# First feed-forward's downs of a two-block transformer kernel: four groups of seven products in a pass instead of three

**Trace summary.** The page is one execution under the profiler, slowest core; times in us unless marked ns, Lnnn a source line. Parts: engine busy times, 40 slices in busy tenths (PEclk is TensorE's granted clock), DMA queues, the critical chain, the costliest instruction groups (busy, mean ns, idle before and its releaser), DMA issues.

```text
span 2460.6 us, 31669 instructions
## 1 busy us (share of the span) xinstructions
PE 2447.8 (99%) x12392; PEld 2073.7 (84%) x12392; DVE 1745.7 (71%) x2093; ACT 1319.1 (54%) x1678; POOL 66.8 (3%) x90
## 2 busy tenths in 40 slices
PE   9999999999999999999999999999999999999998
PEld 8888888888888888888888788888888888888887
DVE  5756767655678777787775457755678779788786
ACT  6444556444555655565555445444646546556453
POOL 0100100000000000000000000000000000000000
PEclk9999999999999999999999999999999999999999
DMA  9655565655555765567557565555564656756763
GB/s 328 207 192 171 166 166 175 226 184 188 190 188 171 247 198 188 188 204 240 182 193 249 156 204 167 163 171 178 164 207 172 220 190 205 222 166 235 217 210 130
DMA packets 256343, 480.98 MB, mean 195 GB/s; under 512 B 23600, under 2 KB 27184, under 8 KB 255584
## 3 DMA queue, kind: packets, MB, share of 16 engines
q1 hardware_dynamic: 251728, 470.98, 57.8%
q0 software_dynamic: 4352, 8.39, 1.9%
q10 hardware_dynamic: 144, 0.03, 0.0%
HBM read 468.85 MB, written 2.13 MB: 191 GB/s over the span
## 4 chain that ended last, share of the span: by engine, by line
PE 96%; DVE 3%; issue 1%; ACT 0%; DVEq 0%; POOLq 0%; ACTq 0%
PE psum L2364 21%; PE psum L2273 14%; PE psum L2275 14%; PE psum L2274 14%; PE psum L2372 11%; PE psum L2589 3%; PE psum L2591 3%; PE psum L2590 3%; PE psum L2608 2%; PE psum L2609 2%; PE psum L2610 2%; PE psum L2329 1%; DVE wl L1460 1%; DVE w_sum L1804 1%; PE psum L2334 1%
## 5 line engine op out<-in xcount | busy, mean ns | idle before, releaser
L1460 DVE TENSOR_TENSOR wl<-raw,wh 128x1024 fp32r<-128x1024 f32 x833 | 1015.1, 1225 | 630.5 <-ACT wh L907 624.7
L907 ACT ACTIVATE wh<-raw 128x1024 fp32r<-128x1024 f32 x833 | 873.5, 1058 | 770.8 <-PE psum L2275 319.5
L2273 PE MATMUL psum<-wh,ha 128*128 128x512 f32 x1248 | 499.5, 400 | 0.0
L2275 PE MATMUL psum<-wh,ha 128*128 128x512 f32 x1248 | 487.2, 390 | 0.0
L2274 PE MATMUL psum<-wl,ha 128*128 128x512 f32 x1248 | 486.7, 390 | 0.0
L2364 PE MATMUL psum<-ha,wh 128*128 128x512 f32 x1344 | 313.1, 390 | 0.0
L2364 PEld LDWEIGHTS psum<-ha,wh 128*128 128x128 f32 x1344 | 249.6, 188 | 50.1
L2275 PEld LDWEIGHTS psum<-wh,ha 128*128 128x128 f32 x1248 | 234.4, 188 | 50.6
L2273 PEld LDWEIGHTS psum<-wh,ha 128*128 128x128 f32 x1248 | 234.8, 188 | 47.6 <-issue 2.5
L2274 PEld LDWEIGHTS psum<-wl,ha 128*128 128x128 f32 x1248 | 235.0, 188 | 44.8
L2364 PE MATMUL psum<-hb,wh 128*128 128x512 f32 x896 | 209.1, 390 | 0.0
(11 more groups left out here) (347 smaller groups left out, 2859.9 us busy)
## 6 DMA issues: line engine op xcount, KB each, us to landing
raw<-in_w_up SPq DMA_DIRECT2D x152, 1024.0 KB, 5.1
raw<-in_w_in SPq DMA_DIRECT2D x116, 1024.0 KB, 5.1
raw<-in_w_down SPq DMA_DIRECT2D x108, 1024.0 KB, 5.1
raw<-in_w_out SPq DMA_DIRECT2D x32, 1024.0 KB, 5.0
raw<-in_w_branch_a SPq DMA_DIRECT2D x8, 1024.0 KB, 5.0
raw<-in_w_branch_b SPq DMA_DIRECT2D x8, 1024.0 KB, 5.0
x_rows<-conv POOLq DMA_DIRECT2D x8, 512.0 KB, 7.3
raw<-in_w_in SPq DMA_DIRECT2D x5, 512.0 KB, 7.6
```

Source lines behind the costliest of these rows:

```text
L907: act.activation(wh[q % SPLIT_SLOTS][:], src, ACT.Copy).then_inc(hi_done, 1)
L1460: dve.tensor_tensor(wl[q % SPLIT_SLOTS][:], src, wh[q % SPLIT_SLOTS][:].bitcast(F32), ALU.subtract).then_inc(lo_done, 1)
L2273: pe.matmul(acc, hi, wh[s][:, c, :], start=first and c == 0, stop=False)
L2275: ins = pe.matmul(acc, lo, wh[s][:, c, :], start=False, stop=last and c == 1)
```

**Timings so far.**

- runs: 2462.27, 2462.6, 2462.7 us, median 2462.6
- profiled execution, span of its core: 2460.6 us
- the profiled execution's own time: not listed apart from these runs; they lie 1.7 to 2.1 us above the span
- PE busy, DVE busy, ACT busy: 2447.8, 1745.7, 1319.1 us
- DMA: 480.98 MB, mean 195 GB/s
- the two downs that change: 773.51 to 856.47 and 1034.29 to 1117.24 us of the span
- the second feed-forward's first three downs: 1849.42, 2021.76 and 2194.07 us, 83.4 us each

**Task.**

```python
u = h2 @ w_up                         # 256 x 2048 @ 2048 x 11264
u = conv of three taps along the rows, per column, plus conv_b
gate, val = split(u)
x = x + (silu(gate) * val) @ w_down   # 256 x 5632 @ 5632 x 2048
```

**Patch.** In the first feed-forward's first two downs, pair 0's group 1 is done by seven products as well: `DOWN1_STEPS` has 44 steps, 16 plain and 28 products, in the order of the second feed-forward's list, except that the two plain steps (0, 6) and (0, 7) stand between the products k = 2 and k = 3 of group (0, 0), as steps 7 and 8, and not behind k = 6. The loads have the second feed-forward's order. The sums' beginning is counted from the product k = 3, the first that uses a sum: s = 3 for group (0, 0), where it was 5, and s = 11 for (0, 1). DVE's last sum of a group waits for the split of k = 3 as before, by its new index, and the first sum of (0, 1) waits for the split of the last product of (0, 0). The count of sums made before a step is taken from the ends of the groups. The copies out of PSUM and the staging move from s = 15, 16, 19, 39 and 40 to 20, 21, 22, 42 and 43.

```diff
-DOWN1_STEPS = [(0, 2), (0, 3), (0, 4), (0, 5), (1, 2), (1, 3), (0, 6), (0, 7)] + seven(0, 0)
-DOWN1_STEPS += [(1, 4), (1, 5), (1, 6), (1, 7)]
+DOWN1_STEPS = [(0, 4), (0, 5), (1, 4), (1, 5)] + seven(0, 0)[:3] + [(0, 6), (0, 7)] + seven(0, 0)[3:]
+DOWN1_STEPS += seven(0, 1) + [(1, 6), (1, 7)]
 DOWN1_STEPS += [(2, 4), (2, 5)] + seven(1, 0) + [(2, 6), (2, 7), (3, 4), (3, 5)] + seven(1, 1) + [(3, 6), (3, 7)]
-DOWN1_LOADS = [(0, 1), (0, 2), (1, 1), (0, 3), (0, 0), (1, 0), (1, 2), (1, 3),
+DOWN1_LOADS = [(0, 2), (1, 2), (0, 0), (1, 0), (0, 3), (0, 1), (1, 1), (1, 3),
                (2, 2), (2, 0), (3, 0), (2, 3), (3, 2), (2, 1), (3, 1), (3, 3)]
+DOWN1_PAIRS_END = [DOWN1_STEPS.index((0, 1, 6)) + 1, DOWN1_STEPS.index((1, 1, 6)) + 1]
...
-    late = steps is DOWN2_STEPS and (pair, group) == (0, 1)
-    return steps.index((pair, group, 0)) - (2 if late else 3)
+    late = steps in (DOWN1_STEPS, DOWN2_STEPS) and (pair, group) == (0, 1)
+    return steps.index((pair, group, 3)) - (5 if late else 6)
...
-                return s0 + sums_begin(steps, b // 2, group) + 8
+                return s0 + max(sums_begin(steps, b // 2, group) + 8, steps.index((b // 2, group, 2)) + 1)
...
-                    if s in (15, 39):
+                    if s in DOWN1_PAIRS_END:
                         act.wait_ge(mm_done, S_DOWN1[p] + s)
-                        copy_shared(p, s // 39)
-                    if s in (16, 19, 40):
-                        b = (16, 19, 40).index(s)
-                        act.wait_ge(mm_done, S_DOWN1[p] + (15, 19, 39)[b])
+                        copy_shared(p, DOWN1_PAIRS_END.index(s))
+                    if s in (21, 22, 43):
+                        b = (21, 22, 43).index(s)
+                        act.wait_ge(mm_done, S_DOWN1[p] + (20, 22, 42)[b])
                         stage_rows(p, b)
...
+            if n == 0 and steps is DOWN1_STEPS and (pair, group) == (0, 1):
+                dve.wait_ge(lo_done, s0 + steps.index((0, 0, 6)) + 1)
...
-                dve.wait_ge(lo_done, q + 4)
+                dve.wait_ge(lo_done, s0 + steps.index((pair, group, 3)) + 1)
```

More of the change, by code:

```diff
@@ L116 @@
 DOWNS += [(S_DOWN2[-1], LOADS_BEFORE + 32 * (UP2_PASSES - 1) + 16, LAST_DOWN2, LAST_LOADS2)]
-SEVENS = [(s0 + n, step[0], step[1]) for s0, _, steps, _ in DOWNS for n, step in enumerate(steps)
-          if len(step) == 3 and step[2] == 0]
+SEVENS_END = [s0 + n for s0, _, steps, _ in DOWNS for n, step in enumerate(steps) if len(step) == 3 and step[2] == 6]
 def sums_begin(steps, pair, group):
-    late = steps is DOWN2_STEPS and (pair, group) == (0, 1)
-    return steps.index((pair, group, 0)) - (2 if late else 3)
+    late = steps in (DOWN1_STEPS, DOWN2_STEPS) and (pair, group) == (0, 1)
+    return steps.index((pair, group, 3)) - (5 if late else 6)
 def load_of(step):
@@ L527, in sums_before @@
     def sums_before(q):
-        return 4 * sum(q >= n + 7 for n, _, _ in SEVENS)
+        return 4 * sum(n < q for n in SEVENS_END)
     FOLDS1 = 4
```

**Outcome.** New time over old: 1.0039, so close to no change.

The changed kernel takes 2472.02 us (median of five runs, 2471.9 to 2472.65), the kernel before on the same chip 2462.27 (2462.16 to 2462.7). The ratio is 1.0039 with a 95% interval of 1.0029 to 1.005: slower by 9.75 us. Forecast were 2472.4 us in a range of 2469.8 to 2475.0, and slower.

What follows compares the result with a forecast made beforehand. PE bounds the kernel, with DVE full in the changed first halves; per pass -1.36 + 5.47 + 0.6 + 0.2 = +4.9 us, two passes +9.8, giving 2472.4 us, range 2469.8 to 2475.0.

Steps and rivals of the forecast that it cites:

- The gain: PE in the two changed passes: four plain steps become seven products, six matmuls fewer, 1.36 us saved a pass.
- The queue of DVE: First half of a changed pass: added splits and sums delay split 18, so PE is 5.47 us late at step 18.
- the number of ops ahead of split 18 decides: DVE in a changed pass: PE's loss follows from the ops queued before that split, the same in any order; 5.47 us.
- The load: SP's load of block 1 for the second group: DVE waits 0.3 to 1.0 us before its first sum, 0.6 taken.
- What was costed at nothing: Changed passes: GpSimd's row additions and ACT's copy of the shared products were to add no time.
- rival C: The edit doesn't do what it says: the new sum's wait on the split counter holds DVE; slower, chance 0.02.
- The pipeline's emptying: DVE's back-to-back ops: by the skill's rule 19 ops take 1.6 us more a pass, 2475.6 us; the forecast used 1.135.
- Rival A: DVE's queue, s = 3 to 14: interleaved plain steps cover the sums, not slower, 2459.9 to 2463.5 us; chance 0.10.
- Rival B: PE's clock falls to half after the wait before step 7, another 11 us a pass, up to 2495; chance 0.04.

Runs made afterwards that it cites:

- e5: Kernel before, three groups, old order, with four more useless VectorE ops at s = 7 to 10 in each of the two passes: 2470.06 us.
- e1: Changed kernel with the two plain steps (0, 6) and (0, 7) moved back behind the first group's last product: 2472.79 us.
- e2: Changed kernel without the four sums of group (0, 1) in each of the two passes: 2466.71 us.
- e6: Changed kernel, SyncE's loads into group (0, 0)'s slots waiting for its last sum and the split of k = 2, not for split 10: 2471.79 us.
- e4: Changed kernel without any sum of pair 0 in the two passes, sum buffers filled with zeros before each: 2463.35 us.
- e7: Kernel before, first two sums of group (0, 0) in the second feed-forward's first three downs moved into the up's last two steps: 2459.62 us.
- e3: Changed kernel without the four sums of group (0, 0) in each of the two passes, buffers zero-filled in the up's last steps: 2468.18 us.

**Why the prediction was right, point by point.**

**The gain.** Six matmuls a pass less: 360 in the windows (361 with the one that starts at a window's end), and the second half without a wait. Confirmed.

**The queue of DVE.** Split 7 at offset 16.18, as counted; split 18 at 37.52 with the load's wait in it, 37.44 counted. The passes are 4.94 and 4.80 longer, +4.9 counted. e5 shows the price by itself, and e1 that the place of the two plain steps is not what matters. The sentence that the number of ops ahead of split 18 decides holds for the whole, with two limits. One e2 shows: what PE lost before step 7 is lost, so ops taken away behind it return less than their length. The other is in the words "in any order": they hold for orders with the same steps ahead of split 18, and e1 is the only one that was tried. One reading was loose and nothing hangs on it: DVE's idle time in a pass before is 82.96 - 70.70 = 12.3 us, not about 11.

**The load.** The wait was to be 0.3 to 1.0 us with 0.6 taken, a choice inside the range; it was 0.58 and 0.43. e6 took it away and gained 0.7 in the pass that can be compared.

**What was costed at nothing.** ACT's copies out of PSUM, the row additions, the new wait on the split counter (rival C): in these passes every idle stretch of PE is ended by a split of DVE, and the one gap that the view shows in DVE from split 7 to split 18 is the load's, which e6 removes while the wait on the split counter stays.

**The pipeline's emptying.** By the rule of the Trainium skill (VectorE: DVE Perf Modes, "The DRAIN you can't avoid") the time was to be 2475.6; measured were 2472.02, and the ops still start some 1.13 us apart (788.48 to 789.61). The same section adds that a next op that is not held starts earlier; I had weighed only its first half, and with the second half the trace agrees. Here the rows decided rightly.

**Rival A** is out by the result, since split 18 had to start before offset 31.4 and starts at 37.52. e1 and e4 show why: the plain steps in between hide nothing of the total, and even without the sums there is no gain.

**Rival B**, the clock, had 0.04, and here my argument was weak. I said that short waits at a clock of 1.00 speak against it; waits of 1.9 us were not in any row that I had, and in two passes of the runs the clock did fall to its lower level behind them. The Trainium skill (TensorE: Matmul & The Clock Gate, Part 1) puts that fall down to idleness; the rows show one in two passes with such a wait (mean clock 0.98) and none in the six others (1.00). The price that I gave, up to 11 us a pass, was far too high: the lower level lasted for seven matmuls in e6, where it cost 1.0 us, and for six in e1, where it cost nothing, since PE was waiting for DVE anyway (both of e1's passes take 88.08). In the changed kernel's profiled execution it did not happen; at e6's price, in one pass, the time would still have lain in the range.

**What to carry to other kernels.**

Before PE's work is cut by a scheme that needs more prepared operands, count the preparing engine's ops ahead of each operand, in order, from a point that the trace shows, and compare with the time at which PE wants it: here that count gave the loss of each pass within 0.1 us. Where the preparing engine is full, another order of the same ops ahead of the same operand moves the waits and leaves their sum (e1); what helps is to take ops out of the full stretch, into idle time ahead of it (e7), and to look at how much idle time there really is (the third fill of e3 and e4 was one too many, and e7's second sum did not fit either). Not tried is a list that puts more plain steps ahead of the second group's products: by the count each would give PE 2.72 us of work for 1.135 us of DVE's, an estimate from the rows above that no run here tests.

**What the runs showed of the hardware that had not been expected.**

Behind a wait of 1.9 to 2.5 us on PE the granted clock fell from 2.4 to 1.2 GHz in two passes of eight: the second of e6 and the second of e1. In the changed kernel's two, e2's two and the first of e1 and of e6, with the same waits before step 6 or 7, it stayed at 1.00. In e6 seven matmuls take 0.427 us each from start to start (1057.46 to 1060.45), then the full rate is back. In e1 it begins with the first matmul behind the wait:

```profile
1055.97 0.79 PE L2610 MATMUL psum<-wh,a_hi 128*128 128x512 f32 x1 [2.47 <-DVE wl L1460]
1056.56 0.63 PE L2611 MATMUL psum<-wl,a_hi 128*128 128x512 f32 x1
...
1058.27 0.63 PE L2612 MATMUL psum<-wh,a_lo 128*128 128x512 f32 x1
1059.38 0.50 PE L2610 MATMUL psum<-wh,a_hi 128*128 128x512 f32 x1 [0.48 <-DVE wl L1460]
```

Why it fell in these two and not in the others, no run here shows.
